# Moving one SBUF buffer by 128 bytes in a three-layer transformer kernel

**Trace summary.** The page is one execution under the profiler, slowest core; times in us unless marked ns, Lnnn a source line. Parts: engine busy times, 40 slices in busy tenths (PEclk is TensorE's granted clock), DMA queues, the critical chain, the costliest instruction groups (busy, mean ns, idle before and its releaser), DMA issues.

```text
span 1030.8 us, 17137 instructions
## 1 busy us (share of the span) xinstructions
PE 995.3 (97%) x6947; PEld 916.5 (89%) x6947; DVE 626.7 (61%) x797; ACT 462.5 (45%) x598; POOL 70.5 (7%) x64
## 2 busy tenths in 40 slices
PE   9799999998999989999999999999999999999997
PEld 8799999996898879999998878989999889989986
DVE  3754545476677675555557567794776565455554
ACT  2544343443565433434344446565554453434342
POOL 2500001004000230000001000000000000000000
PEclk9999999999999999999999999999999999999999
DMA  8566566636732555656562655434655535555541
GB/s 281 182 207 198 200 211 214 203 126 169 198 124 82 164 183 188 196 171 199 168 201 73 182 146 152 135 124 132 196 170 198 167 129 196 188 180 191 177 162 41
DMA packets 142170, 175.27 MB, mean 170 GB/s; under 512 B 7089, under 2 KB 121178, under 8 KB 142118
## 3 DMA queue, kind: packets, MB, share of 16 engines
q1 hardware_dynamic: 138592, 165.50, 50.4%
q0 software_dynamic: 2560, 8.69, 2.6%
q10 hardware_dynamic: 966, 0.35, 0.1%
HBM read 173.43 MB, written 1.09 MB: 169 GB/s over the span
## 4 chain that ended last, share of the span: by engine, by line
PE 82%; DVE 7%; issue 4%; ACT 3%; DMA 1%; POOL 1%; ACTq 1%; SPq 0%; DVEq 0%; POOLq 0%
PE bank L479 81%; DVE w_lo L920 2%; DVE x_lo L1302 2%; DMA raw<-w_up 1%; ACT w_hi L912 1%; ACT x_hi L950 1%; DVE arena L1291 1%; PE bank L682 1%; ACT arena L942 1%; POOL rstd L1823 1%; DMA arena<-lam_p 0%; ACTq L1170 0%; POOL rstd L1758 0%; DVE x_rows L1335 0%; PE bank L582 0%
## 5 line engine op out<-in xcount | busy, mean ns | idle before, releaser
L920 DVE TENSOR_TENSOR w_lo<-raw,w_hi 128x2048 fp32r<-128x2048 f32 (+1 forms) x156 | 354.7, 2278 | 169.8 <-ACT w_hi L912 169.6
L479 PE MATMUL bank<-x_hi,w_hi 128*128 128x256 f32 x1520 | 433.4, 285 | 13.2 <-DVE x_lo L1302 9.2
L479 PE MATMUL bank<-x_hi,w_lo 128*128 128x256 f32 x1520 | 430.5, 283 | 0.0
L479 PE MATMUL bank<-x_lo,w_hi 128*128 128x256 f32 x1520 | 430.4, 283 | 0.0
L912 ACT ACTIVATE w_hi<-raw 128x2048 fp32r<-128x2048 f32 (+1 forms) x157 | 294.8, 1880 | 108.9 <-PE bank L479 95.1
L479 PEld LDWEIGHTS bank<-x_hi,w_hi 128*128 128x128 f32 x1520 | 291.0, 191 | 21.8 <-issue 11.7
L479 PEld LDWEIGHTS bank<-x_lo,w_hi 128*128 128x128 f32 x1520 | 291.1, 191 | 1.8
L479 PEld LDWEIGHTS bank<-x_hi,w_lo 128*128 128x128 f32 x1520 | 291.1, 192 | 0.2
L479 PE MATMUL bank<-w_hi,arena_r 128*128 128x512 f32 x608 | 174.2, 396 | 0.1
L479 PEld LDWEIGHTS bank<-w_hi,arena_r 128*128 128x128 f32 x608 | 112.0, 188 | 23.9 <-issue 0.5
L479 PE MATMUL bank<-w_lo,arena_r 128*128 128x512 f32 x304 | 96.7, 392 | 0.0
(11 more groups left out here) (150 smaller groups left out, 783.9 us busy)
## 6 DMA issues: line engine op xcount, KB each, us to landing
raw<-w_up SPq DMA_DIRECT2D x76, 512.0 KB, 4.5
raw<-w_down SPq DMA_DIRECT2D x76, 512.0 KB, 4.3
raw<-w_in SPq DMA_DIRECT2D x60, 512.0 KB, 4.6
raw<-w_gate SPq DMA_DIRECT2D x44, 512.0 KB, 4.7
raw<-w_qkv SPq DMA_DIRECT2D x24, 512.0 KB, 4.7
raw<-w_o SPq DMA_DIRECT2D x16, 512.0 KB, 4.2
table<-bias_vectors POOLq DMA_DIRECT2D x12, 256.0 KB, 4.9
raw<-w_pa SPq DMA_DIRECT2D x4, 512.0 KB, 4.4
```

Of the source, the lines that this page charges most:

```text
L479: return nc.tensor.matmul(*a, skip_group_check=True, **k)
L920: last = nc.vector.tensor_tensor(o, i, h.bitcast(F32), ALU.subtract)
```

**Timings so far.**

| what | value |
|---|---|
| median of three runs | 1033.21 us |
| profiled execution | 1032.62 us, span 1030.8 us |
| granted TensorE clock, mean | 0.996 |
| TensorE matmul busy | 995.3 us, 97% |
| TensorE weight load busy | 916.5 us, 89% |
| VectorE busy | 626.7 us, 61% |
| ScalarE busy | 462.5 us, 45% |
| GpSimd busy | 70.5 us, 7% |
| DMA | 175.27 MB, mean 170 GB/s |
| chain that ended last | TensorE 82%, VectorE 7%, issue 4%, ScalarE 3% |

**Reference program.**

```python
def first_block(x, ...):
    for i in range(2):
        h = _multiscale_pool(x, ...) if i % 2 == 0 else _diff_attention(x, ...)
        x = _layernorm(ALPHA * x + h, ln_mix_g[i], ln_mix_b[i])
        x = _layernorm(ALPHA * x + _swiglu(x, w_gate[i], w_up[i], w_down[i]), ln_ffn_g[i], ln_ffn_b[i])
    return x

def _swiglu(x, w_gate, w_up, w_down):          # hidden width 2816
    return (jax.nn.silu(x @ w_gate) * (x @ w_up)) @ w_down

def token_mixer(xn, ...):                      # y_a, y_b, y_c: [256, 512] each
    ...
    merged = g[:, :, 0] * (y_a @ w_pa) + g[:, :, 1] * (y_b @ w_pb) + g[:, :, 2] * (y_c @ w_pc)
    return merged @ w_o

def second_block(x, ...):
    x = x + token_mixer(rms_norm(x, norm_mix_g), ...)
    x = x + jnp.square(jax.nn.relu(rms_norm(x, norm_mlp_g) @ w_up)) @ w_down   # hidden width 4096
    return rms_norm(x, final_norm_g)
```

**Patch.** The allocation of `arena_r` grows by 32 fp32 elements (128 bytes) in each partition, and the kernel uses it from element 32 on. All views into it (`h_hi`, `h_lo`, `y_hi`, `y_lo`) follow. A Python name, `BACK`, becomes `BACKWARDS`, with the same value.

```diff
         arena = sb("arena", [P, 13728])
-        arena_r = sb("arena_r", [P, 6144], F32R)
+        arena_r = sb("arena_r", [P, 6144 + 32], F32R)[:, 32:]
...
-        BACK = (slice(P - 1, None, -1), slice(SEQ - 1, None, -1))
+        BACKWARDS = (slice(P - 1, None, -1), slice(SEQ - 1, None, -1))
...
-                    last = V.tensor_tensor_reduce(logit[:, m, c], src, table[:, slot, BACK[i]], -SM, 3e38,
+                    last = V.tensor_tensor_reduce(logit[:, m, c], src, table[:, slot, BACKWARDS[i]], -SM, 3e38,
```

**Estimate beforehand.** The prediction took the kernel to be bound by TensorE, its matmuls busy for 97% of the span. Every term was 0 us, so 1033.2 + 0 = 1033.2 us, with a range of 1031.6 to 1034.8 us.

**After the run.** Change in run time: -0.31%.

The kernel became faster: 1030.43 us (median of 10 runs, 1029.06 to 1032.2) against 1033.79 us for the kernel before (10 runs, 1031.91 to 1035.89) on the same chip. The ratio is 0.9969, with a 95% interval of 0.9961 to 0.9978. The profiled execution took 1030.32 us, its span 1028.5 us.

A forecast was written before the change was run, and what follows sets the result against it.

The forecast's parts named there:

- No instruction, wait or other buffer changes: Whole kernel: only addresses of down-projection and merge weight loads and matmuls, ScalarE rounding and VectorE subtraction move; 0 us.
- ScalarE, VectorE and the weight loads take the same time in differently placed buffers: Writes to arena_r and x_hi: ScalarE 631 ns in both, VectorE 692 and 693; weight loads 188 ns from either.
- The matmul's 395 ns with arena_r stationary, against 389 with x_hi: Matmuls moving w_hi: the 6 ns between medians were put down to the order of surrounding matmuls; 0 us.
- The term that the prediction put at 0 us: Down-projection matmuls with arena_r stationary: claimed not to change duration when the buffer's addresses move; 0 us.
- The strongest way to the other side: 608 matmuls: new offset doubles the 6 ns, all on the chain, 3.6 us, hence 1036.8; slower by over 0.2%: 6%.
- The merge's term: Merge of the three attention branches: its weight loads and matmuls claimed unchanged by the moved addresses; 0 us.

**Why the prediction missed.**

The prediction was no change, 1033.2 us in a range of 1031.6 to 1034.8; the kernel ran in 1030.43 us against 1033.79, 0.31% faster. The main cause: where arena_r lies relative to the weights. In the kernel before, TensorE started the 512-column matmuls of the down projections 232 ns apart by the median; with arena_r moved by 128 bytes against the weights it started them 227 ns apart, and 910 steps, each from one of those matmuls to the next start, fell from 211.5 to 207.4 us.

- **No instruction, wait or other buffer changes, so the time moves only if an instruction's duration hangs on its address.** This held: the order on every engine is the same, and with the buffer moved by 256 bytes instead of 128 the kernel took 1033.62 us, as before (ratio 1.0002).
- **ScalarE, VectorE and the weight loads take the same time in differently placed buffers, so the rows speak against an effect of the address.** The readings were true and still hold (ScalarE 631 ns before, 632 after; VectorE 692 and 693; the down projections' weight load 188 and 188), but they could not carry the conclusion to the matmul, whose median went from 395 to 389 ns while they stayed within 1 ns. The two buffers compared, arena_r and x_hi, did differ in a way that these readings do not show and the matmul's does: moving arena_r by 128 bytes gave it x_hi's 389 ns, and moving x_hi by 128 bytes gave it 394 ns, close to arena_r's 395. So the comparison was the experiment, and its matmul row showed the answer.
- **The matmul's 395 ns with arena_r stationary, against 389 with x_hi, comes from the order of the matmuls around it.** This is the step that failed. It was the price of the distance: with arena_r 128 bytes further on, at distance 0, the same matmuls in the same order take 389 ns. The term that the prediction put at 0 us should have been about -6 ns on the 608 matmuls that move w_hi and -3 ns on the 304 that move w_lo (392 ns before), some -4.6 us; the steps got 4.1 us shorter.
- **The strongest way to the other side: the 6 ns are the price of an offset, and the new offset doubles them, 1036.8 us.** That the 6 ns are such a price was right, but the sign was wrong, as the new offset removed them, and it is the offset from the moving operand that counts (at one and the same place of arena_r, 389 or 395 ns with the weights 128 bytes apart). Of the two rows, that of x_hi, with its 389 ns, was the cheap case.
- **The merge's term is 0 us as well.** A small miss, of the other sign: its steps took 0.3 us more.

That it is the distance between TensorE's two operands, and no absolute position, is shown by two runs with arena_r at one place, 256 bytes beyond that of the kernel before. With only arena_r moved there the matmuls took 395 ns and the kernel 1033.62 us; with the weights and all other buffers moved by 128 bytes as well, 389 ns and 1029.97 us. With only the down projections' part of arena_r moved it took 1030.35 us, so the gain is theirs. It is not tied to arena_r: with x_hi and x_lo moved by 192 bytes as well, and so at distance 64, the kernel took 1016.76 us, against 1030.43. With the two buffers moved, the matmuls of 512 columns with x_hi or x_lo stationary also took the pace of arena_r's at the same distance: 227 ns apart by the median at distance 0, 229 at 64 and 232 at 128.

Nor do the engines or the transfers that write to SBUF meanwhile cause it. Among the steps from one down matmul to the next (those over 260 ns left out) there are about 60 in which VectorE, ScalarE and GpSimd did nothing and no DMA packet was under way: they fell from 231.8 ns on average (62 steps) to 227.1 (61 steps), the full 5 ns. Where VectorE and ScalarE both worked throughout, steps fell less, from 232.8 (76 steps) to 229.9 (80 steps). These lie mostly at the start of a down projection, so whether the writers or the place in the stream holds them back is not shown.

The terms from before to after, out of the traces: -4.1 us in the down projections; +0.3 us in the merge, whose moving operand had profited from the old distance (steps of 118.7 ns on average before, 120 after); +0.7 us in the V projection, where the granted clock from 240 to 256 us fell from 0.89 to 0.79; +0.5 us before the first down matmul. These leave -2.6 us, with the two spans 2.3 us apart; the other 0.3 us is in no single place.

The runs' medians are 3.36 us apart, not 2.3. This goes with the granted clock. The kernel before was profiled in one of its fastest executions, with a mean granted clock of 0.996. On one chip, it and the kernel with the buffer moved by 256 bytes had that clock in 14 of 38 executions; on another chip, none of eight had it. The kernels with the buffer, or its down projections' part, moved by 64 or 128 bytes never had more than 0.995, in 37 executions. Among executions with the same clock the difference is larger: at 0.991 the kernel before took 1033.69 us by the median (four executions) and the one with all buffers moved together by 128 bytes 1030.52 (three); at 0.994 it was 1033.83 (nine) against 1029.36 (two). These are 3.2 and 4.5 us, on either side of the 3.8 us that the steps of the down projections and the merge give. Why the clock of the new placements stays below 0.996 is not shown.

Where the two operands lie, relative to each other, moved the pace by 2% (232 against 227 ns) in one shape and by 5% (120 against 113.7 ns) in another. Through what in the hardware is not shown.

What stays open: why a distance that slows the 512-column case speeds the 256-column one, and why the same 64 bytes gave 113.7 ns on average with arena_r moving in the merge and 117 to 118 ns for most steps with x_hi or x_lo moving.

**What to carry to other kernels.**

In this kernel, whose TensorE matmuls are busy for 97% of the span, the places of the stationary and moving buffers were a tuning knob. To try it elsewhere: pad one of them by 64 or 128 bytes and read the matmuls' start-to-start times by tile. Here such a shift was worth 0.3% on one buffer and a further 1.3% on two others, with no instruction changed; the second gain was half of what the first buffer's prices promised, so measure it. A few nanoseconds between two groups of one shape, multiplied by their count, are a term of the sum until they are explained; and a change of a buffer's size may move the time by this alone, where it shifts the buffers behind it against others (an estimate from the 13.7 us that two pads around x_hi and x_lo brought; no run changed a size in use).

**What the runs showed of the hardware that was not expected.**

- The pace of these fp32 matmuls changed with the distance between stationary and moving operand, counted from the changed kernel. For arena_r, 256 bytes on from its place in the kernel before changed nothing (395 ns, 1033.62 us). Distances of 0, 64 and 128 modulo 256 were run, and no other. For arena_r: 512 columns, stationary, 227 ns apart by the median at distance 0, 229 at 64, 232 at 128 (steps between matmuls that move w_hi); 256 columns, moving, 120, 113.7 and 118.7 ns on average. For x_hi and x_lo together, stationary, the same 227, 229 and 232 ns.
- For arena_r, distance 0 is the best of the three for 512 columns (227 ns) and the worst for 256 (120 ns): with the down projections' views moved alone, one buffer served both at different offsets (207.3 and 33.5 us).
- In the merge, with 256 columns, the weight load of 128x128 took 192 ns at distance 0 and 188 ns at 64 and 128 bytes.
- A stage whose operands were not moved changed with the placement of arena_r: from the V projection to the first head it was 29.55 us in the kernel before and with the 256-byte shift, with a granted clock of 0.89 from 240 to 256 us, and 30.16 to 30.42 us after the change and with the other three placements, at 0.79. It began 0.2 to 1.2 us earlier there than in the kernel before, but with the 256-byte shift it began 0.3 us earlier as well and kept its 29.55 us, so the earlier start alone does not explain it. Each has one trace.
